# A decoder trunk's mixer stage: convolution inputs and keys computed with channels on the partitions

## The edit

The blocks in 0 to 6, 9 and 10 (the inputs of both convolutions and the keys) are multiplied with the weights stationary and the 256 tokens moving, in a new function by_channel, so that their results have channels on the partitions; all five groups of transposes (20 of 128x128 for each layer) and the copies behind them are gone. The values stay in token form (a new function values). The norm factor is now needed along the free axis: TensorE spreads the summed squares to all partitions, ScalarE takes the root, VectorE the reciprocal; VectorE picks the token form out of the same PSUM bank by a product with the identity. VectorE multiplies gate, u, gc, the key blocks by the factor, GpSimd gb; gc takes the square of the factor. by_channel, values, the queries and the blocks kv 0, 2 and 3 do the products with w_hi first and wait for w_lo only before the products with w_lo. The w_hi places of the by_channel blocks are moved by 16 columns, and block in 6 is not moved by 48 any more.

```diff
+BY_CHANNEL = (0, 1, 2, 3, 4, 5, 6, 9, 10)
...
         return not (last_stage(l, stage) or (piece[0] == "gu" and by_twos(l, stage, piece[1])))
-    return stage in ("out", "o")
+    return stage in ("out", "o") or (stage == "in" and piece in BY_CHANNEL)
...
-    if name[1:] == ("in", 6):
-        return 3 * SHIFT
     return SHIFT if shifted(name) else 0
...
+        rinv_twice = scratch[:, 6 * T:7 * T]
+        both_rinv = rinv_bc.rearrange("p (b t) -> p b t", b=1).to_broadcast([P, 2, T])
+        both_rinv_twice = rinv_twice.rearrange("p (b t) -> p b t", b=1).to_broadcast([P, 2, T])
...
         def spread(q):
-            return q % 4 in (0, 3)
+            return q % 4 != 2
...
+                pool.wait_ge(conv_act.sem, conv_act.at(l, "gb"))
+                nc.gpsimd.tensor_tensor(gbT[:, :, :], gbT[:, :, :], both_rinv, ALU.mult
+                                        ).then_inc(conv_pool.sem, conv_pool.one("gb"))
...
+            def mixer_root(l):
+
+                act.wait_ge(s_ssq, norms_by_token(4 * l + 1))
+                A(rinv_bc, DB[1][:, 0:T], ACT.Sqrt, bias=eps[:, 0:1]).then_inc(conv_act.sem, conv_act.one("root"))
...
                 norm_start(4 * l + 1)
                 split(l, "in", 4)
-                mean_squares(4 * l + 1)
+                mixer_root(l)
                 split(l, "in", 5)
-                act.wait_ge(s_rinv, norms_by_token(4 * l + 1))
-                act.wait_ge(s_blk, INDEX[l, "in", 0] + 4)
-                for t in range(TT):
-                    last = A(sig[:, t, :], G[t][:, CC:2 * CC], ACT.Sigmoid, scale=rinv[:, t:t + 1])
-                last.then_inc(conv_act.sem, conv_act.one("sig"))
+                act.wait_ge(conv_dve.sem, conv_dve.at(l, "gate"))
+                A(sig[:, :, :], sig[:, :, :], ACT.Sigmoid).then_inc(conv_act.sem, conv_act.one("sig"))
+                A(rinv_twice, rinv_bc, ACT.Square).then_inc(conv_act.sem, conv_act.one("twice"))
                 split(l, "in", 6)
-
-                act.wait_ge(conv_pe.sem, conv_pe.at(l, "uT"))
-                A(u_pad[:, :, KC - 1:], DB[0][:, :].rearrange("p (c t) -> p c t", c=2), ACT.Copy
-                  ).then_inc(conv_act.sem, conv_act.one("uT"))
+                split(l, "in", 7)
+
+                act.wait_ge(s_blk, INDEX[l, "in", 0] + 6)
+                A(gbT[:, :, :], pair(G[2]), ACT.Copy).then_inc(conv_act.sem, conv_act.one("gb"))
+                split(l, "in", 8)
...
-                split(l, "in", 7)
-
-                act.wait_ge(s_blk, INDEX[l, "in", 0] + 6)
-                for t in range(TT):
-                    last = A(gbc[:, t, :], G[2 + t][:, :], ACT.Copy, scale=rinv[:, t:t + 1])
-                last.then_inc(conv_act.sem, conv_act.one("gbc"))
-                split(l, "in", 8)
                 split(l, "in", 9)
                 q_hi(0)
-                act.wait_ge(conv_pe.sem, conv_pe.at(l, "sT"))
-                A(s_pad[:, :, KS - 1:], DB[1][:, :].rearrange("p (c t) -> p c t", c=2), ACT.Copy
-                  ).then_inc(conv_act.sem, conv_act.one("sT"))
-                act.wait_ge(conv_pe.sem, conv_pe.at(l, "gbT"))
-                A(gbT[:, :, :], DB[2][:, :].rearrange("p (c t) -> p c t", c=2), ACT.Copy
-                  ).then_inc(conv_act.sem, conv_act.one("gbT"))
-                act.drain()
+                act.wait_ge(conv_dve.sem, conv_dve.at(l, "s"))
...
@@ -894,16 +893,13 @@
                 q_hi(1)
                 split(l, "in", 11)
                 split(l, "in", 12)
-                act.wait_ge(s_blk, INDEX[l, "in", 0] + 11)
-                for t in range(TT):
-                    last = A(zqk[:, 1, t, :], G[2 + t][:, :], ACT.Copy, scale=rinv[:, t:t + 1])
-                last.then_inc(att_act.sem, att_act.one("k"))
                 split(l, "kv", 0)
+                act.wait_ge(att_dve.sem, att_dve.at(l, "k"))
+                for b in range(2):
+                    last = A(qk_hi[:, HEADS + 2 * b:HEADS + 2 * b + 2, :], pair(zqk[:, 1, b, :]), ACT.Copy)
+                last.then_inc(att_act.sem, att_act.one("kT"))
                 split(l, "kv", 1)
-                for b in range(2):
-                    act.wait_ge(att_pe.sem, att_pe.at(l, f"kT{b}"))
-                    last = A(qk_hi[:, HEADS + 2 * b:HEADS + 2 * b + 2, :], pair(DB[1 + b]), ACT.Copy)
...
+            def token_squares(q):
+
+                dve.wait_ge(s_stat, norms_by_token(q) - 1)
+                for t in range(TT):
+                    last = V.scalar_tensor_tensor(v_sb[:, 1, tok(t)], STAT_BANKS[q % 4][:, tok(t)], 1.0, ident, ALU.mult, ALU.mult,
+                                                  accum_out=mean_sq[:, t:t + 1])
+                last.then_inc(s_ssq, 1)
+
             def mixer(l):
                 norm_lo(4 * l + 1)
                 channel_squares(4 * l + 1)
                 split(l, "in", 4)
+                token_squares(4 * l + 1)
                 dve.wait_ge(s_par, 16 * l + 16)
                 for i in range(2):
                     q, k = C_LAM + 2 * i * DK, C_LAM + (2 * i + 1) * DK
@@ -1323,18 +1328,22 @@
                 last.then_inc(att_dve.sem, att_dve.one("lam2"))
                 V.tensor_scalar(gsub[:, :], col(C_SUB), col(C_REST), -1.0, ALU.mult, ALU.mult)
-                split(l, "in", 5)
                 if l == 0:
                     dve.wait_ge(s_rmem, 1)
                     for t in range(TT):
                         last = V.tensor_scalar(std[:, tok(t)], ident, rmem[:, t:t + 1], None, ALU.mult)
                     last.then_inc(s_mdiag, 1)
-                dve.wait_ge(s_rinv, norms_by_token(4 * l + 1))
+                dve.wait_ge(conv_act.sem, conv_act.at(l, "root"))
+                V.reciprocal(rinv_bc, rinv_bc).then_inc(conv_dve.sem, conv_dve.one("rinv"))
+                dve.drain()
+                dve.wait_ge(s_blk, INDEX[l, "in", 0] + 4)
+                V.tensor_tensor(sig[:, :, :], pair(G[1]), both_rinv, ALU.mult).then_inc(conv_dve.sem, conv_dve.one("gate"))
+                V.tensor_tensor(u_sb[:, :, :], pair(G[0]), both_rinv, ALU.mult).then_inc(conv_dve.sem, conv_dve.one("u"))
+                split(l, "in", 5)
+                dve.drain()
                 dve.wait_ge(conv_act.sem, conv_act.at(l, "sig"))
-                for t in range(TT):
-                    last = V.scalar_tensor_tensor(u_sb[:, t, :], G[t][:, 0:CC], rinv[:, t:t + 1], sig[:, t, :],
-                                                  ALU.mult, ALU.mult)
-                last.then_inc(conv_dve.sem, conv_dve.one("u"))
+                V.tensor_tensor(u_pad[:, :, KC - 1:], u_sb[:, :, :], sig[:, :, :], ALU.mult)
+                dve.drain()
                 split(l, "in", 6)
                 def taps(ks):
@@ -1361,20 +1370,20 @@
                             V.scalar_tensor_tensor(accs[:, c, :], s_pad[:, c, j:j + T], col(C_SCW + c * KS + j),
                                                    accs[:, c, :], ALU.mult, ALU.add)
                         dve.drain()
+                    dve.wait_ge(conv_pool.sem, conv_pool.at(l, "gb"))
                     V.tensor_tensor(accs[:, :, :], accs[:, :, :], gbT[:, :, :], ALU.mult
                                     ).then_inc(conv_dve.sem, conv_dve.one("sc"))
-                dve.wait_ge(conv_act.sem, conv_act.at(l, "uT"))
                 taps(range(0, 3))
                 split(l, "in", 7)
-                taps(range(3, 8))
+                taps(range(3, 5))
+                dve.wait_ge(s_blk, INDEX[l, "in", 0] + 6)
+                dve.wait_ge(conv_act.sem, conv_act.at(l, "twice"))
+                V.tensor_tensor(gch[:, :, :], pair(G[3]), both_rinv_twice, ALU.mult).then_inc(conv_dve.sem, conv_dve.one("gc"))
+                taps(range(5, 8))
                 split(l, "in", 8)
-                dve.wait_ge(conv_act.sem, conv_act.at(l, "gbc"))
                 dve.wait_ge(s_blk, INDEX[l, "in", 0] + 7)
-                for t in range(TT):
-                    last = V.scalar_tensor_tensor(gch[:, t, :], G[t][:, 0:CC], rinv[:, t:t + 1],
-                                                  gbc[:, t, CC:2 * CC], ALU.mult, ALU.mult)
-                last.then_inc(conv_dve.sem, conv_dve.one("gch"))
+                V.tensor_tensor(s_pad[:, :, KS - 1:], pair(DB[0]), gch[:, :, :], ALU.mult).then_inc(conv_dve.sem, conv_dve.one("s"))
                 taps(range(8, 9))
                 split(l, "in", 9)
                 taps(range(9, 13))
...
-                        last = V.tensor_tensor(qk_lo[:, h, :], pair(DB[1 + b]), qk_hi[:, h, :].bitcast(F32), ALU.subtract)
+                        last = V.tensor_tensor(qk_lo[:, h, :], pair(zqk[:, 1, b, :]), qk_hi[:, h, :].bitcast(F32), ALU.subtract)
...
                     split(l, "in", 10 + n)
                     if n == 0:
                         q_lo(1)
+                    if n == 2:
+                        dve.wait_ge(s_blk, INDEX[l, "in", 0] + 11)
+                        for b in range(2):
+                            last = V.tensor_tensor(pair(zqk[:, 1, b, :]), pair(G[2 + b]), both_rinv, ALU.mult)
```

(104 more changed lines are left out.)

## The program it belongs to

```python
z = rms_norm(x, mix_norm[l]) @ w_in[l]              # 1024 -> 2816 columns
zq, zk, zv, zc, zs = jnp.split(z, ...)              # 512, 512, 512, 512, 768 columns
o_att = diff_attention(q, k, v, lam, slopes)        # 4 heads, 2 x 64 wide, causal with ALiBi
ca, cg = jnp.split(zc, 2, axis=-1)
u = ca * jax.nn.sigmoid(cg)
u = causal_depthwise_conv(u, cc_dw[l]) + cc_dw_b[l] # 31 taps along the tokens
o_cc = jax.nn.silu(layer_norm(u, cc_ln_g[l], cc_ln_b[l]))
gb, gc, hs = jnp.split(zs, 3, axis=-1)
o_sc = gb * causal_depthwise_conv(gc * hs, sc_dw[l])# 3 taps
x = x + jnp.concatenate([o_att, o_cc, o_sc], axis=-1) @ w_out[l]
```

## Where the time went without the edit

| what | value |
|---|---|
| time, median of 3 runs | 1126.3 us (1126.02 to 1126.45) |
| profiled execution: its own time, span | 1126.2 us, 1124.5 us |
| PE busy / share of the chain that ended last | 1117.8 us (99%) / 99% |
| PE weight loads busy | 1051.6 us (94%) |
| DVE busy | 829.3 us (74%) |
| ACT busy | 625.5 us (56%) |
| POOL busy | 27.5 us (2%) |
| granted TensorE clock | 0.999 |

### One profiled run, no edit

How to read it: one execution, slowest core, us unless ns; L and a number is a source line. 1 busy time by engine, 2 the same in 40 slices (tenths; PEclk the granted TensorE clock), 3 DMA queues, 4 the chain that set the end, 5 groups by cost and what they waited for, 6 DMA issues and landing times.

```text
span 1124.5 us, 19625 instructions
## 1 busy us (share of the span) xinstructions
PE 1117.8 (99%) x8266; PEld 1051.6 (94%) x8266; DVE 829.3 (74%) x1116; ACT 625.5 (56%) x859; POOL 27.5 (2%) x50
## 2 busy tenths in 40 slices
PE   9999999999999999999999999999999999999998
PEld 9999999888899999999999999988889999888886
DVE  7766667899977785655686675579998778866764
ACT  6554555547756654444574554465577656645454
POOL 1000000100000000000000000010010100000000
PEclk9999999999999999999999999999999999999999
DMA  8965654644544366555547655554546444556561
GB/s 271 325 209 190 221 174 166 217 155 155 186 164 173 113 234 223 173 198 192 205 158 246 217 185 191 188 176 165 185 150 212 163 151 148 194 196 212 183 194 54
DMA packets 66280, 211.16 MB, mean 188 GB/s; under 512 B 5009, under 2 KB 24081, under 8 KB 61073
## 3 DMA queue, kind: packets, MB, share of 16 engines
q1 hardware_dynamic: 65216, 209.19, 54.7%
q10 hardware_dynamic: 976, 0.73, 0.2%
HBM read 208.85 MB, written 1.05 MB: 187 GB/s over the span
## 4 chain that ended last, share of the span: by engine, by line
PE 99%; DVE 0%; ACT 0%; issue 0%; ACTq 0%; DVEq 0%
PE G L1905 10%; PE G L1906 10%; PE G L1907 10%; PE G L1931 8%; PE D L1737 8%; PE D L1736 8%; PE D L1744 8%; PE G L1939 4%; PE G L1841 4%; PE G L1704 4%; PE G L1708 4%; PE G L1707 4%; PE D L1841 3%; PE G L1850 2%; PE D L1782 2%; PE D L1781 2%
## 5 line engine op out<-in xcount | busy, mean ns | idle before, releaser
L1116 DVE TENSOR_TENSOR w_lo<-w_raw,w_hi 128x2048 fp32r<-128x2048 f32 (+3 forms) x260 | 452.6, 1747 | 108.8 <-ACT w_hi L680 107.6
L680 ACT ACTIVATE w_hi<-w_raw 128x2048 fp32r<-128x2048 f32 (+3 forms) x260 | 383.2, 1481 | 168.8 <-PE G L1907 112.1
L1905 PE MATMUL G<-a,w_hi 128*128 128x256 f32 x990 | 273.8, 277 | 0.3 <-DVE w_lo L1116 0.3
L1907 PE MATMUL G<-a,w_lo 128*128 128x256 f32 x990 | 273.3, 276 | 0.0
L1906 PE MATMUL G<-a,w_hi 128*128 128x256 f32 x990 | 273.3, 276 | 0.0
L1905 PEld LDWEIGHTS G<-a,w_hi 128*128 128x128 f32 x990 | 185.8, 188 | 0.7 <-DVE w_lo L1116 0.5
L1906 PEld LDWEIGHTS G<-a,w_hi 128*128 128x128 f32 x990 | 185.8, 188 | 0.0
L1907 PEld LDWEIGHTS G<-a,w_lo 128*128 128x128 f32 x990 | 185.8, 188 | 0.0
L1744 PE MATMUL D<-hT_hi,w_lo 128*128 128x256 f32 x528 | 145.7, 276 | 0.0
L1736 PE MATMUL D<-hT_hi,w_hi 128*128 128x256 f32 x528 | 145.7, 276 | 0.0
L1737 PE MATMUL D<-hT_lo,w_hi 128*128 128x256 f32 x528 | 145.7, 276 | 0.0
(11 more groups left out here) (297 smaller groups left out, 1776.6 us busy)
## 6 DMA issues: line engine op xcount, KB each, us to landing
w_raw<-w_dram SPq DMA_DIRECT2D x120, 1024.0 KB, 5.0
w_raw<-w_dram SPq DMA_DIRECT2D x143, 512.0 KB, 5.2
m_raw<-memT_dram SPq DMA_DIRECT2D x2, 1024.0 KB, 9.2
w_raw<-w_dram SPq DMA_DIRECT2D x6, 256.0 KB, 6.1
w_raw<-w_dram SPq DMA_DIRECT2D x8, 128.0 KB, 4.4
vx<-mem_dram SPq DMA_DIRECT2D x1, 1024.0 KB, 11.9
out_dram<-vx SPq DMA_DIRECT2D x3, 256.0 KB, 2.1
m_raw<-x_dram SPq DMA_DIRECT2D x2, 256.0 KB, 4.6
```

The lines of the kernel that those rows point to most:

```text
L680: A(w_hi[:, part_hi(i)], w_raw[:, part(i)], ACT.Copy).then_inc(s_hi, 1)
L1116: V.tensor_tensor(w_lo[:, part_lo(i)], w_raw[:, part(i)], w_hi[:, part_hi(i)].bitcast(F32), ALU.subtract).then_inc(s_lo, 1)
L1905: M(out, whi[:, w], a_hi[:, k, :], start=(k, u) == (0, 0), stop=False, skip_group_check=True)
L1907: last = M(out, wlo[:, w], a_hi[:, k, :], start=False, stop=k == KD - 1, skip_group_check=True)
```

## Forecast, written ahead of the run

TensorE was taken to bound the mixer, with VectorE full: 2.6 us saved a layer, some 2.3 us waited at S(0), leaving 0.3 plus perhaps 0.5 us. Sum: 1126.3 - 2 x 0.8, about 1124.7 us, range 1121.0 to 1127.8.

## Timing with the edit

New time over old: 1.0064, so slower.

| | before | after |
|---|---|---|
| time, median (six runs each) | 1126.38 us | 1133.24 us |
| ratio, 95% interval | | 1.0064 [1.0054, 1.0074] |
| profiled execution: its own time, span | 1126.2, 1124.5 us | 1133.28, 1131.5 us |
| PE busy, ACT busy | 1117.8, 625.5 us | 1116.4, 622.0 us |
| DVE busy | 829.3 us | 841.7 us |

A forecast was written before the change was run, and what follows sets the result against it.

The forecast's parts named there:

- Turning the operands is free: Mixer's projection: 256-column matmuls start 0.11 us apart against 0.23 us for 512, with twice as many, so no added TensorE time.
- The removed transposes and restarts are worth 2.6 us a layer, 5.2 us in all: TensorE in the mixer: 20 transposes a layer take 2.2 us; with slow restarts and mean-square products, 2.6 us saved.
- VectorE's early idle time takes up the early additions, and klo comes 1.3 us later, by the key products alone: VectorE before klo: reciprocal, gate, u and token form fit early idle time; two key products delay klo about 1.3 us.
- the 0.5 us that VectorE might gain by getting ahead: VectorE early in the mixer: idle time might let it get ahead, perhaps 0.5 us more gain a layer.
- Klo's margin of 1.6 us ahead of S(0) is subtracted from its lateness: Before S(0): klo done at 249.68 us, score products begin at 251.26 us; this 1.6 us was counted as slack.
- TensorE will wait at S(0) for klo, some 2.3 us: At S(0): TensorE arrives 2.6 us earlier, klo about 1.3 us later, margin 1.6 us; wait some 2.3 us a layer.
- The late wait for w_lo helps the blocks, not klo: In the projection: waiting late for w_lo helps the blocks but does not bring klo earlier; no size given.
- The way named to the other side: VectorE additions, drains and ScalarE's root and sigmoid delay klo another 1.5 us a layer: 1128 us; slower by over 0.2%: 0.14.

## Afterwards

### Why the prediction was wrong

The main cause: VectorE is a second bound of the mixer, nearly as tight as TensorE, and the change gave it more to do ahead of the work that TensorE waits for. VectorE begins klo, the low part of the keys, later after the mixer's first matmul than before, by 3.26 us in layer 0 and 3.07 us in layer 1. It does not catch up within the stage. TensorE starts kv 4, the fifth of the eight blocks that project the memory to keys and values behind the first score products S(0), 3.36 and 3.52 us late, and these together are the 6.9 us measured (1133.24 against 1126.38 us). With 6.8 us a layer of the long convolution's taps taken off VectorE, the changed kernel took 1121.51 us, 4.7 us under the kernel before on the same chip.

Point by point:

- **Turning the operands is free: right.** Blocks 1 to 3 of the mixer start at the same intervals in both kernels (2.72 us for a block of 1024 columns), and with VectorE's taps left out nothing of the new form was to be seen.
- **The removed transposes and restarts are worth 2.6 us a layer, 5.2 us in all: right.** With taps left out, the way from the mixer's start to S(0) was 2.6 us shorter than before in each layer (60.76 against 63.34 us in layer 0), and the time 4.7 us.
- **VectorE's early idle time takes up the early additions, and klo comes 1.3 us later, by the key products alone: the first step that failed.** Klo came 3.26 us later. Its parts, from the two timelines of layer 0, each counted from the mixer's start: 0.54 us at the first tap, 1.72 us up to the w_lo of block in 8, 0.19 us won back at the product for the short convolution, 1.19 us for the keys. Only the last was in the forecast, and the 0.5 us that VectorE might gain by getting ahead did not come.
  - The early additions fill VectorE's idle time (2.03 + 0.48 + 0.84 + 0.21 us before) and overflow it by 0.54 us. They are two more operations for the spread squares (0.85 us), the reciprocal (1.75 us for 256 columns), the picking of the token form and the products for gate and u. With the reciprocal replaced by an operation of 0.29 us klo came 0.47 us earlier in layer 0 and 0.29 us in layer 1, and the kernel took 1132.04 us, 1.2 us less, with an interval that overlaps the changed kernel's.
  - The 1.72 us are the product of gc (0.69 us), which came on top, and GpSimd's product of gb beside VectorE's taps: four taps took 2.72 instead of 1.67 us. The prediction named neither. With GpSimd's product cut to one token klo came 1.0 us earlier in each layer and the kernel took 1131.30 us, 1.9 us less. The Trainium skill, "SBUF — State Buffer", section "SBUF: two separate sides", says that GpSimd and a VectorE operation with two SBUF inputs lock a shared pair of ports against each other for a whole instruction. The taps have two SBUF inputs, and 1.25 us of GpSimd's 1.57 us lie beside them (its row begins at 210.96 us, the taps' at 211.28 us), so the 1.05 us agrees with such a lock; no run here shows the lock itself.
  - Without the key products klo came 1.2 us earlier in each layer and the kernel took 1130.31 us, 2.9 us less. The lateness of klo left, 3.26 less 1.2 us, twice, is 4.1 us; measured were 4.3 us over the kernel before.
- **Klo's margin of 1.6 us ahead of S(0) is subtracted from its lateness: the second step that failed.** A layer's sum was 1.3 us of lateness less 1.6 us of margin less the hoped 0.5 us, which is -0.8 us; the 2.6 us of TensorE drop out of it. The runs showed 3.26 us of lateness (3.07 in layer 1), no margin that lasted and no 0.5 us. That makes some 4 us a layer, or 8 of the 8.5 us between 1124.7 and 1133.24 us. The margin holds at S(0) alone, which came 1.74 us late. Behind it VectorE has no idle time in which to catch up. With TensorE's wait for klo filled by other matmuls, kv 1 came only 1.66 us late, but at kv 4 TensorE waited 1.00 us for VectorE and was 2.99 us late.
- **TensorE will wait at S(0) for klo, some 2.3 us: right in place, and near in size (2.71 us in each layer) by luck.** Two of its terms were wrong and cancel: TensorE came 0.97 us earlier and not 2.6, largely because it had already waited 1.27 us at block in 9, and klo came 3.26 us later and not 1.3.
- **Not foreseen: the wait at block in 9.** The low part of the first queries is late as well (2.07 us at its start), so TensorE waits 1.27 us (layer 0) and 1.55 us (layer 1) there. By the timelines it adds nothing to the loss, as wherever TensorE waited for klo, S(0) began 1.34 us after klo did: with GpSimd's product cut, the wait at in 9 shrank by 1.0 us a layer and the wait at S(0) stayed 2.71 us.
- **Not foreseen: the clock.** After the 2.71 us wait the granted clock fell to 0.50, 1.2 GHz, and kv 1 came another 1.5 us late. With the wait filled by matmuls the clock stayed at full level and kv 1 came 1.6 us earlier, but 1.0 us was waited again for VectorE at kv 4, and the kernel took 1132.63 us, 0.6 us less, with an interval that overlaps. So the clock took what was left of the margin and hardly more.
- **The late wait for w_lo helps the blocks, not klo: right.** No new wait for a block's w_lo showed, and it saved nothing, as none was there before.
- **The way named to the other side** (klo and all behind it another 1.5 us late a layer, 1128 us) came near in klo's lateness (2.8 us against 3.26), but subtracted the margin as well and so had too small a price. Of its causes the drains and the chain with ScalarE's root and sigmoid hardly counted: VectorE's timeline of layer 0 shows no wait from 191.70 to 263 us. That moving one place is no cure was shown by klo and the first queries put earlier in VectorE's order: the waits moved to kv 1 (3.7 us in each layer) and the kernel took 1134.16 us.

The underlying misreading: TensorE alone was taken as the bound of the mixer, since no wait of it showed. The prediction called VectorE full and still read a margin of 1.6 us at one signal as slack, and counted late work only directly ahead of klo. In the kernel before VectorE was busy for 9.78 of 10 us at the end of the projection (245 to 255 us), and for 47.2 of 49 us behind it (254 to 303 us), so there was next to no slack to use.

What stays open: the spread squares and the picking of the token form were not run by themselves, and the split of the early 0.54 us among the additions is therefore argued from the timeline, not shown. The kernel before was not run with taps left out.

### What to carry to other kernels

Where a second engine is busy nearly all the time through a stage (here 96 to 98%), treat it as a bound of its own: add up all that the change gives it from the stage's first idle gap on, less the idle time that is really there, and carry that lateness to the end of the stage, not to one wait. A margin at one signal is no slack when the engine behind it is full. Moving work off TensorE onto such an engine lost 6.9 us here, though TensorE showed no wait in the stage before. To tell "too much work" from "wrong order", change the order alone: if the wait moves on with the same release time, it is the work.

### What the runs showed of the hardware

- VectorE's reciprocal of 128x256 fp32 took 1.75 us; a product and sum with constants on the same tile took 0.29 us. The Trainium skill, "VectorE: DVE Perf Modes", section "First, the fixed hardware budget", describes the reciprocal as an iterative divide with a repeat count of 8, and the sixfold time agrees in kind.
- GpSimd's product of two 128x512 SBUF tensors stretched four VectorE taps beside it from 1.67 to 2.72 us; this work given to GpSimd was not free for VectorE.
- TensorE's wait of 2.71 us at S(0) was followed, about 1 to 2 us after it resumed, by a granted clock of 0.50 in five of six cases: in both layers of the changed kernel and of the one with GpSimd's product cut, and in layer 1 of the one with the reciprocal replaced. In layer 0 of that last one the clock stayed at 1.00 after the same wait. Waits of 1.1 to 1.6 us, at block in 9 and at S(0) with the key products left out, were not followed by a fall.
